# Hybrid decoder block on one core: where a convolution chunk stands in an attention step

## The edit

In each step the first convolution chunk moves on TensorE from behind the last transposes (and the conditioning sums of steps 4 and 7) to a place between the first two logits and the first two transposes. In the steps that follow a step with two chunks (`between_last`: 3 and 6) it stands between the last two logits and the last two transposes. Second chunks, and all other engines' programs, stay as they are.

```diff
+            between_last = [h + 1 for h in twice]
+
...
                     if h == 1 and pair == 0:
                         for n in range(before):
                             pe.wait_ge(*conv_taken(n))
+                    if h < HEADS and pair == (1 if h in between_last else 0):
+                        conv_chunk(step_chunks(h)[0])
                     if h >= 1:
                         probs_transposed(h - 1, 2 * pair)
                         probs_transposed(h - 1, 2 * pair + 1)
                 if h in (4, 7):
                     late_modulation((h - 4) // 3)
-                if h < HEADS:
-                    conv_chunk(step_chunks(h)[0])
                 if h >= 2 and h % 2 == 0:
                     weighted_values(h // 2 - 1)
```

## What the kernel has to compute

```python
p = h @ w_in[l]
cb, cc, ch, q, k, v, fg = jnp.split(p, cuts, axis=-1)
y_conv = short_gated_conv(cb, cc, ch, conv_w[l])      # cb * conv3(cc * ch)
q = rms_norm(q, q_norm_g[l]); k = rms_norm(k, k_norm_g[l])
log_f = jax.nn.log_sigmoid(fg + b_fgate[l])
y_att = forgetting_attention(q, k, v, log_f)          # softmax(q k^T/8 + F_q - F_k, causal) @ v
x = x + g1[:, None, :] * (jnp.concatenate([y_conv, y_att], axis=-1) @ w_out[l])
...
x = x + g2[:, None, :] * peer_ffn(h2, ...)            # product-key experts
```

## Baseline

| what | value |
|---|---|
| median of 3 runs | 1555.78 us (1549.3 to 1556.19) |
| profiled execution: its time / its span | 1550.75 us / 1548.8 us |
| TensorE (PE) busy | 1503.9 us, 97% |
| VectorE (DVE), ScalarE (ACT), GpSimd (POOL) busy | 86%, 47%, 66% |
| mean granted TensorE clock | 0.984 of full speed |
| 136 to 164 us of the span (steps 1 to 3) | PE busy 23.66 of 28.00 us, clock 0.94 |
| 164 to 182 us (steps 3 and 4) | PE busy 16.09 of 18.00 us, clock 0.91 |
| 182 to 222 us (steps 4 to 7) | PE busy 38.54 of 40.00 us, clock 1.00 |
| 222 to 240 us (steps 7 and 8, output projection begins) | PE busy 17.04 of 18.00 us, clock 1.00 |

### Its profile

How to read it: one execution, slowest core, us unless ns; L and a number is a source line. 1 busy time by engine, 2 the same in 40 slices (tenths; PEclk the granted TensorE clock), 3 DMA queues, 4 the chain that set the end, 5 groups by cost and what they waited for, 6 DMA issues and landing times.

```text
span 1548.8 us, 23407 instructions
## 1 busy us (share of the span) xinstructions
PE 1503.9 (97%) x8070; PEld 1255.4 (81%) x8070; DVE 1332.3 (86%) x2291; ACT 722.3 (47%) x1113; POOL 1020.7 (66%) x724
## 2 busy tenths in 40 slices
PE   6998999999999999999989999999999999999998
PEld 4886678888887888888868888888888888788886
DVE  6496577578999999988978999999899999898997
ACT  4544342433445555555444444444444444444443
POOL 3542223333798777778957777777777777777771
PEclk8999999899999999999999999999999999999999
DMA  9334446332577889898968999999999999999994
GB/s 327 126 102 136 152 144 226 128 92 82 177 235 230 262 277 297 275 295 271 325 253 324 387 373 402 397 374 395 388 365 410 379 398 380 366 395 391 375 404 171
DMA packets 219588, 444.68 MB, mean 287 GB/s; under 512 B 22360, under 2 KB 128984, under 8 KB 219232
## 3 DMA queue, kind: packets, MB, share of 16 engines
q1 hardware_dynamic: 174432, 309.04, 57.3%
q0 software_dynamic: 45056, 134.38, 22.3%
HBM read 407.68 MB, written 35.67 MB: 286 GB/s over the span
## 4 chain that ended last, share of the span: by engine, by line
PE 62%; POOL 15%; DVE 12%; issue 5%; DVEq 2%; DMA 1%; ACT 1%; SPq 0%; PEldq 0%; ACTq 0%
PE ps L1489 9%; PE ps L1490 9%; PE ps L1491 9%; POOL rows L663 8%; POOL coef L669 8%; PE ps L1803 4%; PE ps L1738 4%; PE ps L1739 4%; PE ps L1740 4%; PE ps L1787 3%; PE ps L1790 3%; PE ps L1793 3%; PE ps L1752 2%; PE ps L1573 2%; PE ps L1621 1%
## 5 line engine op out<-in xcount | busy, mean ns | idle before, releaser
L629 POOL TENSOR_TENSOR wlo<-raw,whi 128x1024 fp32r<-128x1024 f32 x178 | 434.4, 2457 | 307.4 <-ACT whi L700 306.9
L1489 PE MATMUL ps<-ahi,whi 128*128 128x256 f32 (+1 forms) x1296 | 398.2, 307 | 5.2 <-DVE zbuf L1131 1.9
L1490 PE MATMUL ps<-alo,whi 128*128 128x256 f32 (+1 forms) x1296 | 396.0, 306 | 0.0
L1491 PE MATMUL ps<-ahi,wlo 128*128 128x256 f32 (+1 forms) x1296 | 395.9, 306 | 0.0
L663 POOL DMA_INDIRECT rows<-w_stream,row_at x256 | 289.6, 1131 | 89.8 <-issue 77.1
L669 POOL DMA_INDIRECT coef<-gelu_spill,coef_at x256 | 279.9, 1093 | 78.1 <-issue 78.1
L1422 DVE SCALAR_TENSOR_TENSOR ps<-rows,coef,ps 128x1024 f32<-128x1024 f32 x252 | 256.8, 1019 | 11.9 <-DMA rows<-w_stream,row_at 1.1
L1489 PEld LDWEIGHTS ps<-ahi,whi 128*128 128x128 f32 x1296 | 247.1, 191 | 21.8 <-DVE zbuf L1131 2.1
L1490 PEld LDWEIGHTS ps<-alo,whi 128*128 128x128 f32 x1296 | 247.3, 191 | 15.4
L700 ACT ACTIVATE whi<-raw 128x1024 fp32r<-128x1024 f32 x176 | 186.2, 1060 | 150.9 <-PE ps L1740 94.1
L1491 PEld LDWEIGHTS ps<-ahi,wlo 128*128 128x128 f32 x1296 | 247.1, 191 | 11.0
(11 more groups left out here) (244 smaller groups left out, 2344.4 us busy)
## 6 DMA issues: line engine op xcount, KB each, us to landing
raw<-w_stream SPq DMA_DIRECT2D x304, 512.0 KB, 5.1
values_in<-w_stream SPq DMA_DIRECT2D x128, 512.0 KB, 7.3
ada<-w_ada SPq DMA_DIRECT2D x32, 512.0 KB, 4.3
gelu_spill<-gout SPq DMA_DIRECT2D x64, 256.0 KB, 5.2
gate_spill<-gblock SPq DMA_DIRECT2D x8, 2048.0 KB, 10.6
gates<-gate_spill SPq DMA_DIRECT2D x32, 512.0 KB, 9.0
ada<-w_ada SPq DMA_DIRECT2D x32, 256.0 KB, 7.2
rows<-w_stream,row_at POOLq DMA_INDIRECT x256, 7.4
```

The source lines that it names most:

```text
L629: g.tensor_tensor(wlo[:, s, :], raw[:, s, :], whi[:, s, :].bitcast(F32), ALU.subtract)\
L1489: mm(out, shi, mhi, start=n == 0, stop=False)
L1490: mm(out, shi, mlo, start=False, stop=False)
L1491: last = mm(out, slo, mhi, start=False, stop=n == len(pairs) - 1)
```

## A guess before measuring

TensorE, 97% busy, was taken to bound the kernel; 3 + 2 + 4 + 5 = 14 us idle, plus 3 us slow products, less 2 us slack, gave about 15 us on 1555.8: 1570 us, range 1556 to 1579.

## Timing with the edit

New time over old: 1.0207, so slower.

The changed kernel took 1588.37 us (median of 10 executions, 1584.86 to 1592.11), the kernel before 1556.16 us on the same chip (1549.3 to 1566.3): 1.0207 times the time, 95% interval 1.0183 to 1.0231, some 32 us more.

What follows compares the result with a forecast made beforehand.

Steps and rivals of the forecast that it cites:

- Behind step 5: TensorE after step 5's last logits, while VectorE needs 12.4 us to step 6's first: some 3 us idle, plus about 2 us bank wait.
- Behind step 7: End of the attention stage: transposes could start at 223.7 but probabilities end at 227.73, so 4 us idle on TensorE.
- Steps 2, 3 and 6: About 5 us on TensorE: bank waits, weighted values right behind their transposes, step 3's exponentials behind the moved chunk.
- The wait of step 2's third logits: TensorE waiting for VectorE in step 2: the 4.34 us wait stays, since one chunk still lies ahead of it.
- Slow matmuls behind the pauses: TensorE products run slow after pauses, as after the 4.34 and 1.91 us ones: 3 us added for more such pauses.
- Slack at the stage's end: At the end of the attention stage: 2 us taken off the predicted loss.
- The way to "not slower": Earlier first logits let VectorE run ahead, the 4.34 us wait and its slow stretch vanish, new waits stay small: about 1551 us.
- The exponentials: ScalarE's exponentials of step 3, behind the moved chunk: one part of the about 5 us for steps 2, 3 and 6.

## Afterwards

### Why the prediction was wrong in size and right in kind

The direction and the mechanism held, the size did not: 1570 us were forecast, 15 us more than before, and 1588.37 measured, some 32 more, outside the range that ended at 1579 us.

**Main cause.** The change spent one convolution chunk early, ahead of step 0's last logits, and moved every later chunk one stretch forward (a stretch runs from a step's fourth logits to the next step's third, which wait for VectorE). Behind the fourth logits of steps 2, 5 and 7 TensorE then had one chunk less to do while VectorE worked through softmax, convolution and conditioning rows; behind those of steps 3 and 6 it had one more. In the attention stage, 142.15 us long instead of 111.93, TensorE idled 29.6 us instead of 9.65, and after the pauses its matmuls ran slow, 10.3 us more for the same 513. When chunk and first logits were swapped without that shift, the kernel took 1.0016 times the time of the kernel before (0.9990 to 1.0041), so a chunk between the first logits and the first transposes costs nothing by itself that can be measured. The later place of the chunks of steps 3 and 6 has a part (below); over half of the loss, by the medians, is left for the shift. With 21 of the 24 conditioning tiles that VectorE adds up between the steps' logits left out of both kernels, their stages differed by 13.0 us instead of 30.2.

**The prediction's sum of new TensorE idle time, 3 + 2 + 4 + 5 = 14 us, measured 19.9.** Its terms:

- Behind step 5, 3 us for the next third logits and 2 for a chunk's PSUM bank: 5.14 and 1.91 us. VectorE took 14.3 us from step 5's last logits to step 6's first, not the 12.6 of the trace before (206.26 - 193.66; the prediction wrote 12.4), because one normalising group took 3.06 us instead of 1.27.
- Behind step 7, 4 us for the probabilities that the ninth step transposes: 4.07.
- Steps 2, 3 and 6, 5 us for bank waits, for weighted values right behind their transposes and for step 3's exponentials: 8.1 (step 2's weighted values and second chunk 0.43 + 0.41, step 3's third logits 3.32, step 4's 2.65, bank waits 0.34 in each of steps 3 and 6, step 6's weighted values 0.62). This is the term that failed in kind: the prediction listed step 2 among the steps with one chunk less, but priced only bank waits and weighted values for it, and gave the third logits of step 3 no wait. They waited 3.32 us, of which some 2.75 are conditioning rows of VectorE that took longer than their like (4.70 us for two instead of 2.67, 2.00 for one instead of 1.28).
- The wait of step 2's third logits, 4.34 us, said to stay: 5.31.

Together 20.2 us; less some small waits that came and went, 19.9.

**No term stood for longer VectorE instructions.** In the stage VectorE was busy 82.12 us instead of 70.89 with one instruction more (158 and 157). Its instructions on the way to the waiting third logits took 1.96 us longer than their like ahead of step 2, 2.75 ahead of step 3, 1.95 ahead of step 4 and 1.79 ahead of step 6. That is some 8.5 of the 16.4 us that these logits waited, an estimate that takes the rest of VectorE's chain as it was. Each of these instructions ran beside one of GpSimd, as the last section shows.

**Slow matmuls behind the pauses: 3 us added, 10.3 measured.** This is the largest miss. The trace before showed two slow stretches, after its pauses of 4.34 and 1.91 us, and the first alone cost some 1.6 us: from step 2's third logits to its chunk TensorE took 3.57 us (146.68 to 150.25), for the same work in step 4 2.01 (178.42 to 180.43). The prediction forecast pauses of 3, 2 and 4 us and more in three other steps, and added 3 us for all their slow stretches together. The changed kernel's stretches behind the pauses (granted clock in the third column from the end):

```profile
154.95:158.40 3.45, 3.45 (x6) 1.44 (x7) 0.86 (x4) 0.00 (x0) 0.00 (x0) 0.50 0.81 254
173.13:176.40 3.27, 3.27 (x5) 1.35 (x6) 0.86 (x4) 0.00 (x0) 0.00 (x0) 0.50 0.68 193
196.42:200.00 3.58, 3.58 (x9) 1.78 (x10) 1.19 (x5) 0.00 (x0) 0.00 (x0) 0.57 0.73 222
228.07:231.20 3.13, 3.13 (x5) 1.36 (x6) 0.85 (x4) 0.00 (x0) 0.00 (x0) 0.52 0.83 260
257.27:265.00 7.73, 7.08 (x26) 3.73 (x26) 4.38 (x5) 2.26 (x5) 0.00 (x0) 0.50 0.58 152
```

0.50 is the lower of the two levels, 1.2 of 2.4 GHz. Every third-logits wait and the last pause is followed by it. The Trainium skill ("TensorE: Matmul & The Clock Gate", Part 1, What's actually happening) says that the gate passes half or all of the pulses by how busy TensorE has lately been; this trace agrees, with 0.50 to 0.57 behind pauses of 2.65 to 5.31 us. That the pauses caused the slow stretches was read from the traces and not tested by itself. It fits that matmul time rose by 3.8 us instead of 10.3 between the two kernels without 21 conditioning tiles, where logits waited 1.5 us in all instead of 17.1.

**Slack at the stage's end, for which the prediction took 2 us off: none.** The part behind the stage took 3.2 us more, not less; no cause for that was looked for, and executions of one kernel differ by more.

**The way to "not slower"**, that earlier first logits let VectorE run ahead until the 4.34 us wait goes, did not happen. VectorE read the first logits only after its rows, in program order, and that wait became 5.31 us.

**The exponentials** behind the moved chunks: ScalarE first copies the last transposes of a step, which in steps 3 and 6 now stand behind the chunk. The prediction saw this for step 3 and not for step 6. VectorE waited 7.43 us for them in step 3 and 8.82 in step 6, where it had waited for none and 1.77 before:

```profile
189.32 0.18 DVE L1187 RECIPROCAL stat<-stat 128x4 f32<-128x4 f32 x1 [7.43 <-ACT probs L816]
```

With those two chunks back behind the last transposes, the 2.65 us wait of step 4's third logits went, the stage was 5.7 us shorter, and the kernel took 1.0131 times the time before (1.0080 to 1.0182) instead of 1.0207. How much of the total is theirs stays open: 6 us by the stage, 12 by the medians. With step 7's chunk alone put back behind its step's last transposes, nothing was gained that can be measured (1.0199): the 4.07 us pause at the end went, and one of 4.48 us came at step 7's third logits, which its chunk had covered.

### What to carry to other kernels

When filler work moves in a loop, count how much of it lies in each stretch between one wait and the next, the first and last pass included; a piece spent early, where nothing waits, is missing at the end and wherever a pass had two. Price each stretch that lost a piece by the other engine's whole chain, from the row that releases it to the row that is waited for, and add to the pauses the slow matmuls that follow most of them, here 10.3 us to 19.9. When the order on one engine moves, look also at which instructions of the other engines now run side by side. Compare with the pure swap before you blame the place.

### What the hardware showed that was not expected

The clock does not follow a pause's length alone. Behind the 2.25 us bank wait of step 3 it fell about 1.1 us into the chunk, behind the 1.91 us wait of step 5 it did not fall at all, while before the change a wait of 1.91 us was followed by a fall (0.50 from 171.2 us on). The changed kernel:

```profile
180.06:183.05 2.99, 2.99 (x9) 2.30 (x8) 1.68 (x3) 0.00 (x0) 0.00 (x0) 0.50 0.00 1
215.60:221.00 5.40, 5.40 (x24) 4.48 (x25) 5.06 (x8) 2.03 (x5) 2.39 (x1) 1.00 0.22 85
```

Single VectorE instructions are up to 2.2 us longer than their like. A first conditioning row took 2.71 us where another of the same run took 0.76, two later rows 4.70 instead of 2.67, and a normalising group of four 3.06 instead of 1.27; in these last two one instruction is the long one. The traces show what the long ones have in common: each began while GpSimd subtracted a piece of weights (`wlo<-raw,whi`) and ended at most 1.1 us after that did. In the changed kernel, three times the subtraction (POOL) and the VectorE instruction beside it, then a first row that met none:

```profile
146.33 2.87 POOL L629 TENSOR_TENSOR wlo<-raw,whi 128x1024 fp32r<-128x1024 f32 x1 [8.47 <-ACT whi L700]
...
147.04 2.71 DVE L1020 TENSOR_SCALAR adasum<-ada,silu 128x1024 f32<-128x1024 f32 x1
...
163.46 2.39 POOL L629 TENSOR_TENSOR wlo<-raw,whi 128x1024 fp32r<-128x1024 f32 x1 [14.27 <-ACT whi L700]
...
163.61 4.70 DVE L1022 SCALAR_TENSOR_TENSOR adasum<-ada,silu,adasum 128x1024 f32<-128x1024 f32 x2
...
217.71 2.39 POOL L629 TENSOR_TENSOR wlo<-raw,whi 128x1024 fp32r<-128x1024 f32 x1 [8.72 <-ACT whi L700]
...
218.11 3.06 DVE L1190 TENSOR_SCALAR probs<-probs,stat 128x128 f32<-128x128 f32 x4
...
257.31 0.76 DVE L1020 TENSOR_SCALAR adasum<-ada,silu 128x1024 f32<-128x1024 f32 x1
```

In the attention stage of the changed kernel eight instructions were lengthened so, by 14.6 us together, in that of the kernel before two, by 3.7 us. VectorE's reads of logits from PSUM beside such a subtraction kept their length (0.56 us at 179.32 in the kernel before, as elsewhere, with GpSimd at it from 178.50 to 180.86). No run took GpSimd's work away, so that it is what holds VectorE up is read from the times and not tested.
